# Seven projection tiles of the first block, issued ahead of a head's thin products and no longer in between them

**Trace summary.** How to read it: one execution, slowest core, us unless ns; L and a number is a source line. 1 busy time by engine, 2 the same in 40 slices (tenths; PEclk the granted TensorE clock), 3 DMA queues, 4 the chain that set the end, 5 groups by cost and what they waited for, 6 DMA issues and landing times.

```text
span 1624.6 us, 23265 instructions
## 1 busy us (share of the span) xinstructions
PE 1544.8 (95%) x8656; PEld 1350.5 (83%) x8656; DVE 1167.6 (72%) x1256; ACT 930.9 (57%) x920; POOL 76.9 (5%) x90
## 2 busy tenths in 40 slices
PE   7999989999999989999989999999999999999994
PEld 5799778999999879986868888888888888888883
DVE  4755566555445696654468888888988888898887
ACT  4434544433334543333257786877778687777865
POOL 0012100000000000201020000000000000000001
PEclk9989999999999999977979999999999999999997
DMA  8567524797455422433189999999999999999983
GB/s 223 132 127 138 114 82 101 218 298 221 129 151 169 128 78 79 137 117 97 33 341 339 378 391 353 391 349 405 369 378 393 351 394 350 403 368 384 391 318 124
DMA packets 215874, 403.87 MB, mean 249 GB/s; under 512 B 15763, under 2 KB 132799, under 8 KB 215682
## 3 DMA queue, kind: packets, MB, share of 16 engines
q1 hardware_dynamic: 204400, 372.89, 66.7%
q0 software_dynamic: 6208, 22.06, 4.4%
q10 hardware_dynamic: 5202, 8.03, 1.5%
HBM read 372.65 MB, written 30.28 MB: 248 GB/s over the span
## 4 chain that ended last, share of the span: by engine, by line
PE 82%; DVE 8%; ACT 4%; issue 3%; DMA 2%; POOL 0%; ACTq 0%; SPq 0%; POOLq 0%; DVEq 0%
PE bank L479 24%; PE bank L480 23%; PE bank L481 23%; PE bank L679 2%; PE bank L936 1%; DVE dense_lo L1669 1%; PE bank L1075 1%; DVE w_lo L2172 1%; ACT dense_hi L1273 1%; PE bank L1046 1%; ACT w_hi L1568 1%; PE bank L721 1%; PE bank L584 1%; PE bank L671 1%; DVE arena L1778 1%
## 5 line engine op out<-in xcount | busy, mean ns | idle before, releaser
L2172 DVE TENSOR_TENSOR w_lo<-arena,w_hi 128x2048 fp32r<-128x2048 f32 (+1 forms) x284 | 606.4, 2169 | 104.0 <-ACT w_hi L1568 102.8
L1568 ACT ACTIVATE w_hi<-arena 128x2048 fp32r<-128x2048 f32 (+1 forms) x284 | 507.7, 1820 | 131.1 <-PE bank L481 118.6
L479 PE MATMUL bank<-w_hi,xg_hi 128*128 128x512 f32 (+1 forms) x768 | 288.0, 375 | 6.1 <-DVE w_lo L2172 4.7
L1669 DVE TENSOR_TENSOR dense_lo<-ring,dense_hi 128x2048 fp32r<-128x2048 f32 (+1 forms) x78 | 167.9, 2153 | 166.5 <-ACT dense_hi L1273 166.4
L480 PE MATMUL bank<-w_lo,xg_hi 128*128 128x512 f32 (+1 forms) x768 | 286.6, 373 | 0.0
L481 PE MATMUL bank<-w_hi,xg_lo 128*128 128x512 f32 (+1 forms) x768 | 285.8, 372 | 0.0
L1273 ACT ACTIVATE dense_hi<-ring 128x2048 fp32r<-128x2048 f32 (+1 forms) x78 | 140.6, 1803 | 161.1 <-PE bank L481 139.7
L479 PE MATMUL bank<-h_hi,dense_hi 128*128 128x320 f32 x512 | 171.9, 336 | 13.2 <-DVE h_lo_a L1675 5.2
L479 PEld LDWEIGHTS bank<-w_hi,xg_hi 128*128 128x128 f32 x768 | 144.9, 189 | 35.1 <-DVE w_lo L2172 7.6
L481 PEld LDWEIGHTS bank<-w_hi,xg_lo 128*128 128x128 f32 x768 | 144.5, 188 | 26.0
L480 PEld LDWEIGHTS bank<-w_lo,xg_hi 128*128 128x128 f32 x768 | 144.9, 189 | 25.0
(11 more groups left out here) (391 smaller groups left out, 2376.4 us busy)
## 6 DMA issues: line engine op xcount, KB each, us to landing
arena<-in_w_moe_down SPq DMA_DIRECT2D x176, 512.0 KB, 6.3
arena<-in_w_moe_gate SPq DMA_DIRECT2D x128, 512.0 KB, 6.9
arena<-in_w_moe_up SPq DMA_DIRECT2D x128, 512.0 KB, 6.7
arena<-in_w_moe_gate SPq DMA_DIRECT2D x64, 384.0 KB, 4.1
arena<-in_w_moe_up SPq DMA_DIRECT2D x64, 384.0 KB, 3.8
ring<-in_w_in_ab SPq DMA_DIRECT2D x32, 512.0 KB, 9.0
ring<-in_w_in_c SPq DMA_DIRECT2D x32, 512.0 KB, 4.7
expert_rows<-ZERO SPq DMA_DIRECT2D x12, 1024.0 KB, 7.5
```

What stands on the lines that cost most here:

```text
L479: mm(out, left[0], right[0], start=start, stop=False)
L1568: fn(WH[SLOT_OF[p]][:, 0:unit_size(p)], STAGE[:, s, 0:unit_size(p)], ACT.Copy).then_inc(S("unit_hi"), 1)
L1669: v.tensor_tensor(unit_flat(n, DWL), unit_flat(n, DST), unit_flat(n, DWH).bitcast(F32), ALU.subtract).then_inc(S("dense_split"), 1)
L2172: v.tensor_tensor(WL[w][:, 0:n], STAGE[:, s, 0:n], WH[w][:, 0:n].bitcast(F32), ALU.subtract).then_inc(S("unit_split"), 1)
```

**Starting point.**

| | us |
|---|---|
| median of 3 executions | 1622.94 (1620.73 to 1624.58) |
| the profiled execution, its own time | 1626.39 |
| its span in the profile | 1624.6 |
| TensorE busy | 1544.8 (95%) |
| VectorE busy | 1167.6 (72%) |
| ScalarE busy | 930.9 (57%) |

**Task.**

```python
def _retention(q, k, v, state):          # one chunk
    intra = einsum(einsum(q, k) * decay, v)
    inter = einsum(q, S) * q_dec
    S_new = S * chunk_dec + einsum(k * k_dec, v)
def _mlstm(q, k, v, i_pre, log_f, C, n, m):
    s = einsum(q, k) * w
    num = einsum(s, v) + w_prev * einsum(q, C)
    den = sum(s) + w_prev * einsum(q, n)
    h = num / maximum(abs(den), exp(-m_t))
    C_new = dec * C + einsum(k * w_end, v)
```

**Change tried.** The word `along` is taken out of the table at all seven places. Six stand ahead of `weigh2` to `weigh7`, one ahead of `state5`. TensorE then issues all eight k-steps of the tile, and after them the thin products. At `state5` the product of the prompt's state moves too: it came after the samples' products, and now comes ahead of them. No instruction is added or dropped, and the other engines' order stays.

```diff
-    silu0 weigh1 mq3 ... silu3 wh mk1 along weigh2 silu4 conv5 mk2
-    along weigh3 center0 wl state2 wh silu5 mk3 ... silu6 wl mv3
-    score4 mo0 along weigh4 wh silu7 mv4 ... conv_out center3 wh
-    shift6 mo2 along weigh5 finish5 center4 rg0 along state5 center5 var0 root0 score6 mix0 mix1 wh wl wh mo3
-    along weigh6 gate0 rg1 shift7 gate1 rg2 finish6 state6 score7 mix2 mix3 rg3 along weigh7 wl gate2 state7
+    silu0 weigh1 mq3 ... silu3 wh mk1 weigh2 silu4 conv5 mk2
+    weigh3 center0 wl state2 wh silu5 mk3 ... silu6 wl mv3
+    score4 mo0 weigh4 wh silu7 mv4 ... conv_out center3 wh
+    shift6 mo2 weigh5 finish5 center4 rg0 state5 center5 var0 root0 score6 mix0 mix1 wh wl wh mo3
+    weigh6 gate0 rg1 shift7 gate1 rg2 finish6 state6 score7 mix2 mix3 rg3 weigh7 wl gate2 state7
```

More of the change, by code:

```diff
@@ L59 @@
     rq gates rk rope0 columns rope1 rv mq0 score0 mq1 weigh0 score1 conv0 state0 conv1 wl conv2 mq2 score2 wl wh
-    silu0 weigh1 mq3 state1 silu1 conv3 wh score3 silu2 mk0 conv4 silu3 wh mk1 along weigh2 silu4 conv5 mk2
-    along weigh3 center0 wl state2 wh silu5 mk3 mv0 state3 center1 conv6 wl mv1 conv7 wh mv2 shift4 silu6 wl mv3
-    score4 mo0 along weigh4 wh silu7 mv4 shift5 finish4 mv5 center2 wl score5 mo1 state4 wl conv_out center3 wh
-    shift6 mo2 along weigh5 finish5 center4 rg0 along state5 center5 var0 root0 score6 mix0 mix1 wh wl wh mo3
-    along weigh6 gate0 rg1 shift7 gate1 rg2 finish6 state6 score7 mix2 mix3 rg3 along weigh7 wl gate2 state7
+    silu0 weigh1 mq3 state1 silu1 conv3 wh score3 silu2 mk0 conv4 silu3 wh mk1 weigh2 silu4 conv5 mk2
+    weigh3 center0 wl state2 wh silu5 mk3 mv0 state3 center1 conv6 wl mv1 conv7 wh mv2 shift4 silu6 wl mv3
+    score4 mo0 weigh4 wh silu7 mv4 shift5 finish4 mv5 center2 wl score5 mo1 state4 wl conv_out center3 wh
+    shift6 mo2 weigh5 finish5 center4 rg0 state5 center5 var0 root0 score6 mix0 mix1 wh wl wh mo3
+    weigh6 gate0 rg1 shift7 gate1 rg2 finish6 state6 score7 mix2 mix3 rg3 weigh7 wl gate2 state7
     mix4 center6 finish7 wh mix5 n_out center7 wl gate3
```

**Predicted.** The prediction took TensorE, busy nearly without a gap from 114 to 236 us, to carry the chain of waits, with stretches on VectorE and ScalarE. -2.1 - 0.3 + 0.4 = -2.0 us gave 1620.9 us, 8 times in 10 between 1617.4 and 1624.6.

**After the run.** Run time stayed within half a per cent, up by 0.31%.

The changed kernel takes 1628.76 us (median of 20 runs, 1623.58 to 1632.34); the kernel before, timed beside it, 1622.91 us (median of 20, 1619.38 to 1627.05). The medians lie 5.8 us apart. The ratio is 1.0031, with a 95% interval of 1.0021 to 1.0042, which is 3.4 to 6.8 us. The profiled execution has a span of 1627.2 us, only 2.6 us more than the one of the kernel before: in that one the clock had also fallen at heads 0 and 1, ahead of the change, and in this one only at head 0.

A forecast was written before the change was run, and what follows sets the result against it.

The forecast's parts named there:

- the six places: At weigh2 to weigh7: plain order instead of weaving gains 0 to 0.1 us a place, 0.3 us in all.
- The place at the new states of head 5: At state5: pairs of 32-row products one behind the other take 2.9 us, not 5.0 us, a gain of 2.1 us.
- Head 7's denominator: At head 7: VectorE waits for the denominator, which comes later, and the rest of the mixer hangs on it; 0.4 us lost.
- the middle heads: At the middle heads: later numerators and denominators cost nothing, since VectorE has other work or waits for something later.
- The strongest way to slower: Later numerators and denominators on the path at six weigh places, 5.4 us against 2.1 us: 1626.2 us; slower by over 0.2%: 0.10.

**Why the prediction was wrong.**

It forecast 1620.9 us, 0.12% faster, and the kernel takes 1628.76 us, 0.31% slower. It gave slower by over 0.2% one chance in ten.

The main cause: with a head's thin products issued together, TensorE's granted clock often drops to its lower level behind them and stays there for some microseconds, so that the following denominator and wide k-steps take almost twice as long. After the plain products of head 4 a k-step took 0.64 us and not 0.36 us, the granted clock was 0.72 over 12 us where it had been 1.00, and that stage alone grew by 3.0 us. Two runs show that it is the standing together and not the order of results: with the thin products together but ahead of most of the tile, so that results come earlier than before, the kernel took 1628.9 us; with the numerators and denominators of heads 4 to 6 as late as in the change, but a wide k-step between the pieces of the state products, it took 1622.78 us; the kernel before took 1623.14 us beside both. And with the plain order at heads 4 to 7 alone, where the clock happened to hold at heads 6 and 7, the stages of these two changed by 0.00 and 0.02 us.

Point by point:

- At the six places where a head's sums over the values now stand behind a whole tile, the order was said to be worth 0 to 0.1 us each. This is the step that failed. It priced the instructions, and left out that their order also decides the clock of what stands behind them. The price at one clock was right in size: at heads 2 and 3, where the clock stayed at 1.00 from 114 to 136 us, the stretch from head 3's scores to the first centre product shrank from 18.01 to 17.87 us, 0.07 us a place. (The lengths it compared, 1.95 and 2.04 us, overlap their neighbours. From start to next start the sixteen take 1.81 us in a row and 4 x 0.36 = 1.44 us in pieces, but the k-steps between the pieces take 0.53 and not 0.45 us.) At heads 4 to 7 the clock did not hold, and their stages grew by 2.99, 0.33, 1.50 and 1.19 us.
- The place at the new states of head 5 was said to be worth 2.1 us. This was right in mechanism and size: with only this place and heads 2 and 3 plain, the stretch between its neighbouring centre products shrank by 2.23 us. That this gain reaches the end of the program is not shown: that kernel took 1621.66 us beside 1623.14 us, within the noise. In the change only 0.85 us of it is left, since the clock was down from the head before.
- Head 7's denominator was said to come 0.4 us later and to cost that. This was mis-sized. With heads 4 to 7 plain and the clock at 1.00 at head 7, VectorE began on the denominator 8.70 us behind the last product ahead of the tile, where before it was 8.68 us. Before, TensorE had waited 0.16 us for VectorE inside this tile, ahead of the numerator; with all k-steps ahead of it this wait is gone. What head 7 lost in the change, 1.19 us, goes with the clock, 0.89 from 225 to 236 us.
- At the middle heads later results were said to cost nothing. This was right: with heads 4 to 6 as late, but woven, their stages changed by 0.08 us at most.
- The strongest way to slower was said to be later numerators and denominators on the path at all six places, 1626.2 us. Its direction came true, its mechanism did not: the run with early results was slower all the same, the run with late ones was not.

The sign was to be read before the change. In the kernel before, head 1's products stood in a row without weaving, and the granted clock was 1.00 from 98 to 103 us and 0.58 from 103 to 107 us. TensorE's timeline of that kernel shows what followed:

```profile
103.02 0.40 PE L479 MATMUL bank<-h_hi,dense_hi 128*128 128x320 f32 x1
...
104.25 0.47 PE L479 MATMUL bank<-h_hi,dense_hi 128*128 128x320 f32 x1
...
105.05 0.47 PE L479 MATMUL bank<-h_hi,dense_hi 128*128 128x320 f32 x1
...
107.28 0.31 PE L479 MATMUL bank<-h_hi,dense_hi 128*128 128x320 f32 x1
...
107.72 0.31 PE L479 MATMUL bank<-h_hi,dense_hi 128*128 128x320 f32 x1
```

The product behind the run starts at 103.02 us; a k-step then takes 105.05 - 104.25 = 0.80 us, and from about 107 us on again 107.72 - 107.28 = 0.44 us. The prediction took the length of the sixteen products from just ahead of these rows, and did not use the rows behind. The two rates are the levels of 1.2 and 2.4 GHz that the Trainium skill gives on the page "TensorE: Matmul & The Clock Gate", section "What's actually happening"; the trace agrees, with 0.80 us against 0.44 us for the same k-step.

**What to carry to other kernels.**

Weaving a wide tile between thin products can be worth nothing by the products' own durations and still pay, because it keeps the granted clock up; when such an order is taken apart, read the granted clock and the length of the wide matmuls behind every place where thin products already stand in a row. The choice is by place: where the thin products were 32-row ones in short pairs, weaving cost 2.2 us. Taking it out only there, and at heads 2 and 3, where no trace shows a fall, gave 1621.66 us beside 1623.14 us, a gain that twelve runs leave unproven.

**What the runs showed of the hardware.**

- The clock fell while TensorE was busy by its records, 12.00 of 12 us at head 4. The Trainium skill, on the page "TensorE: Matmul & The Clock Gate", section "What's actually happening", puts the lower level down to idle time. The traces agree at another place: behind a wait of 3.28 us that ended at 242.02 us the kernel before ran at 0.50 up to 246 us. At heads 4 to 7 they do not: in the changed kernel TensorE had been busy without a gap for 6.5 us or more ahead of each of its four falls, and only small float32 products in a row stood directly ahead. What the chip looks at was not measured.
- The fall is not certain at any one place. Of the twelve plain places at heads 4 to 7 in three profiled executions, nine are followed by a stretch at the lower level: heads 4 and 5 in all three, head 6 in one, head 7 in two. None of the twelve woven ones in the three others is. Denominators are not needed for it: heads 0 and 1 have none and stand plain in all six kernels, and the clock fell in seven of these twelve places, while at heads 2 and 3 it held in all six plain ones. Why these differ was not tested. At head 1 the clock fell in the trace of the kernel before and held in that of the changed one, though no kernel here changes its order. So a single trace is compared stage by stage, and the times by their medians.
- Behind head 4's plain products in the changed kernel the clock came back after wide matmuls from 157.24 to 161.87 us. In the kernel with heads 4 to 7 plain and `state5` woven it was 0.53 over the stretch from 193 to 203 us, in the first half of which wide k-steps and 32-row pairs took turns.
- 32-row products in pairs between full-width k-steps cost much more than in a row: four pairs with k-steps 5.0 us, against 2.9 us one behind the other. The Trainium skill, on the page "TensorEngine Tiling (Array Packing)", section "Key Properties", says that a change of the tiling mode drains the engine. The extra 2.2 us fit that, but no run here tells such a drain from another cost of the changeover.
